# Two row blocks to a chunk of the latents' product, and a peer query for each of the first two heads in tile 0

### What does this kernel compute?

```python
h = h + hybrid_mixer(rms_norm(h, g1), w_in, ...)            # proj = xn @ w_in; c_q, c_kv, k_r, conv_in = split(proj)
h = h + memory_cross_attention(rms_norm(h, g2), mem, ...)
hn = rms_norm(h, g3)
q = (hn @ w_peer_query).reshape(B, S, 8, 2, 128)
sub_scores = einsum('bshpd,hpnd->bshpn', q, peer_sub_keys)
top_s, top_i = top_k(sub_scores, 16)                        # 16 of 128 keys, twice
best_s, best_pos = top_k(top_s[..., 0, :, None] + top_s[..., 1, None, :], 16)
expert_idx = take_along_axis(cand_i, best_pos)
a = gelu(einsum('thkd,td->thk', peer_u[expert_idx], hn))
h = h + einsum('thk,thkd->td', a * softmax(best_s), peer_v[expert_idx])
out = rms_norm(h, g4)
```

### What does the change do?

The latents' product takes two blocks of 128 weight rows in one chunk, in all tiles: four chunks of 256 x 416 in place of eight of 128 x 416, at four places of the schedule in place of eight. In tile 0 `peer_00` is split by head into `peer_a` and `peer_b`, products of 256 columns with four chunks of 256 x 256 each; each is copied, transposed, scored and saved by itself, and head 0's choice waits for `peer_a`'s scores alone. `peer_01` goes to another bank, and the loads of constants that are placed by a chunk's number are placed four numbers earlier.

```diff
-           "peer_00": ("w_peer_query", 0, 512), "peer_01": ("w_peer_query", 512, 512),
+           "peer_a": ("w_peer_query", 0, 256), "peer_b": ("w_peer_query", 256, 256), "peer_01": ("w_peer_query", 512, 512),
...
+PAIRED = {"latent", "peer_a", "peer_b"}
+def chunks_of(which):
+    return KT // 2 if which in PAIRED else KT
...
-         + gemm("peer_00", 0, 4) + [("turn", "expert_gain"), ("peer_row",)] + gemm("peer_00", 4) + [("quarter_copy", 0)] + gemm("peer_01", 0, 1)
-         + [("turn", "peer_00"), ("keep", "peer_00")] + gemm("peer_01", 1, 2) + [("quarter_scores", 0), ("quarter_save", 0)]
-         + gemm("peer_01", 2) + [("quarter_copy", 1), ("turn", "peer_01"), ("keep", "peer_01"), ("quarter_scores", 1),
-                               ("quarter_save", 1)]
+         + gemm("peer_a", 0, 3) + [("turn", "expert_gain"), ("peer_row",)] + gemm("peer_a", 3) + [("early_copy", 0)]
+         + gemm("peer_b", 0, 2) + [("turn", "peer_a"), ("keep", "peer_a")] + gemm("peer_b", 2, 3)
+         + [("early_scores", 0), ("early_save", 0)] + gemm("peer_b", 3) + [("early_copy", 1)] + gemm("peer_01", 0, 2)
+         + [("turn", "peer_b"), ("keep", "peer_b")] + gemm("peer_01", 2, 3) + [("early_scores", 1), ("early_save", 1)]
+         + gemm("peer_01", 3) + [("early_copy", 2), ("turn", "peer_01"), ("keep", "peer_01"), ("early_scores", 2),
+                                 ("early_save", 2)]
...
-                  *chunks("latent", 3, 3, 4, 4, 5, 5, 6, 6),
+                  *chunks("latent", 3, 4, 5, 6),
...
-                sp.dma_start(wring[:, place(n), 0:cols], dram[name][k * P:(k + 1) * P, col:col + cols]) \
-                  .then_inc(w_landed[place(n)], 16)
+                if which in PAIRED:
+                    sp.dma_start(wring[:, place(n), 0:2 * cols].rearrange("p (a c) -> p a c", a=2),
+                                 dram[name][2 * k * P:2 * (k + 1) * P, col:col + cols]
+                                 .rearrange("(a p) c -> p a c", p=P)).then_inc(w_landed[place(n)], 16)
+                else:
+                    sp.dma_start(wring[:, place(n), 0:cols], dram[name][k * P:(k + 1) * P, col:col + cols]) \
+                      .then_inc(w_landed[place(n)], 16)
...
             def sub_topk(t, first, many, hop):
                 if hop == 0:
-                    dve.wait_ge(sub_saved, of_tile(t, 4, first // 2 + 1))
+                    dve.wait_ge(sub_saved, first + 1 if (t, first) in ((0, 0), (0, 1))
+                                else scores_number(t, first // 2 + 1))
...
                 if which == "latent":
-                    last = pe.matmul(latent_bank(t)[:, 0:LATENT], tb[:, k, :], wring[:, place(n), 0:LATENT],
-                                     start=start, stop=stop)
+                    for a in range(2):
+                        last = pe.matmul(latent_bank(t)[:, 0:LATENT], tb[:, 2 * k + a, :],
+                                         wring[:, place(n), a * LATENT:(a + 1) * LATENT],
+                                         start=start and a == 0, stop=stop and a == 1)
...
-                elif which in ("peer_00", "peer_01"):
-                    last = pe.matmul(g[:, int(which == "peer_01"), :], ta[:, k, :], wring[:, place(n), 0:512],
-                                     start=start, stop=stop)
+                elif which in ("peer_a", "peer_b"):
+                    for a in range(2):
+                        last = pe.matmul(g[:, int(which == "peer_b"), 0:256], ta[:, 2 * k + a, :],
+                                         wring[:, place(n), a * 256:(a + 1) * 256],
+                                         start=start and a == 0, stop=stop and a == 1)
+                elif which == "peer_01":
+                    last = pe.matmul(g[:, 2, :], ta[:, k, :], wring[:, place(n), 0:512], start=start, stop=stop)
```

More of the change, by code:

```diff
@@ L42 @@
            "mem_out": ("w_mem_out", 0, 1024), "peer_0": ("w_peer_query", 0, 1024),
-           "peer_00": ("w_peer_query", 0, 512), "peer_01": ("w_peer_query", 512, 512),
+           "peer_a": ("w_peer_query", 0, 256), "peer_b": ("w_peer_query", 256, 256), "peer_01": ("w_peer_query", 512, 512),
            "peer_1": ("w_peer_query", 1024, 1024)}
 TURNS = {"latents": 1, "conv": 1, "q": 2, "k": 2, "attention": 1, "mem_input": 2, "mem_query": 2,
-         "mem_probs": 2, "mem_output": 2, "peer_input": 2, "peer_0": 2, "peer_1": 2, "peer_00": 1, "peer_01": 1, "memory_keys": 4, "expert_gain": 2,
+         "mem_probs": 2, "mem_output": 2, "peer_input": 2, "peer_0": 2, "peer_1": 2, "peer_a": 1, "peer_b": 1, "peer_01": 1, "memory_keys": 4, "expert_gain": 2,
          "final_gain": 2, "x": 2}
@@ L60, in pairs, with gemm @@
     return [divmod(i, TAPS) for i in range(batch * TAP_BATCH, (batch + 1) * TAP_BATCH)]
-def gemm(which, first=0, end=KT):
-    return [("times", which, k) for k in range(first, end)]
+PAIRED = {"latent", "peer_a", "peer_b"}
+def chunks_of(which):
+    return KT // 2 if which in PAIRED else KT
+def gemm(which, first=0, end=None):
+    return [("times", which, k) for k in range(first, chunks_of(which) if end is None else end)]
 def choice(first, many=2):
@@ L255 @@
 BANK_NUMBER, BANK_AT, BANK_AFTER = bank_order()
-SECOND_BANK = {"latent": "x", "mem_query": "mem_input", "mem_out": "mem_output", "peer_0": "peer_input", "peer_00": "peer_input"}
+SECOND_BANK = {"latent": "x", "mem_query": "mem_input", "mem_out": "mem_output", "peer_0": "peer_input", "peer_a": "peer_input"}
 GAINS = [(t, args[0]) for t, name, *args in PROGRAM if name == "gain"]
@@ L467, in build @@
         pq_saved = sem("peer_query_saved")
-        pq_quarter = sem("peer_query_quarter_saved")
+        pq_early = sem("peer_query_of_first_heads_saved")
         sub_ready = sem("sub_scores_ready")
@@ L526, in chunk_landed, with scores_number, early_bank @@
             return w_landed[place(n)], 16 * (n // WRING + 1)
+        def scores_number(t, banks):
+            return of_tile(t, 4, banks) + (1 if t or banks > 1 else 0)
+        def early_bank(part):
+            return g[:, 3, :] if part == 2 else g[:, part, 256:512]
         def gain_number(t, what):
@@ L531, in used_all @@
         def used_all(t, which):
-            return w_used, CHUNK_NUMBER[t, which, KT - 1] + 1
+            return w_used, CHUNK_NUMBER[t, which, chunks_of(which) - 1] + 1
         def bank_filled(t, what, n=0):
@@ L612, in _ @@
             sp.dma_start(tb[:, :, :], dram["xT"]).then_inc(x_landed, 16)
-            inputs_at = {chunks_before(t, ("mem_add",) if t else ("quarter_copy", 1)) + WRING: t + 1
+            inputs_at = {chunks_before(t, ("mem_add",) if t else ("early_copy", 2)) + WRING: t + 1
                          for t in range(TILES - 1)}
             for n in range(len(CHUNKS)):
-                if n == 2:
+                if n == 1:
                     inputs(0)
@@ L622, in _ @@
                         (latent_g[:, Q_RANK:], dram["kv_latent_g"].to_broadcast([P, KV_RANK]))])
+                if n == KT:
+                    constants("memory_t", [(memkv_gT[:, :], dram["memkv_gT"]), (memn_t, dram["memT"])])
                 if n == KT + 4:
-                    constants("memory_t", [(memkv_gT[:, :], dram["memkv_gT"]), (memn_t, dram["memT"])])
-                if n == 2 * KT:
                     constants("mask", [(mask[:, :], dram["mask"][LAST * P:, :])])
@@ L630, in _ @@
                         (conv_wT[:, :, :], dram["conv_wT"]), (conv_p[:, :, :], dram["conv_p"])])
-                if n == 2 * KT + 4:
+                if n == 2 * KT:
                     constants("memory", [
@@ L634, in _ @@
                         (mem_row, dram["mem"].rearrange("(m p) d -> p m d", p=P))])
-                if n == 5 * KT:
+                if n == 5 * KT - 4:
                     constants("experts", [
@@ L796, in keep @@
                     dst = {"mem_query": tb, "mem_probs": tb, "mem_output": ta, "peer_0": qp_t, "peer_1": qp_t,
-                           "peer_00": qp_t, "peer_01": qp_t[:, 4:8, :]}[what]
+                           "peer_a": qp_t, "peer_b": qp_t[:, 2:4, :], "peer_01": qp_t[:, 4:8, :]}[what]
+                    many = 2 if what in ("peer_a", "peer_b") else 4
                     for n in range(TURNS[what]):
-                        drain(t, what, n, dst[:, 4 * n:4 * n + 4, :])
+                        drain(t, what, n, dst[:, 4 * n:4 * n + many, :], blocks=many)
             def tap_diagonals(t, b):
@@ L873, in peer_copy, with early_copy, early_save @@
                 act.activation(row_b[:, :], g01, ACT.Copy, scale=rinv[:, 3:4]).then_inc(pq_saved, 1)
-            def quarter_copy(t, n):
+            def early_copy(t, part):
                 act.wait_ge(*expert_row(t))
-                act.wait_ge(*used_all(t, f"peer_0{n}"))
-                act.activation(row_b[:, n * 512:(n + 1) * 512], g[:, n, :], ACT.Copy, scale=rinv[:, 3:4]) \
-                   .then_inc(pq_saved if n else pq_quarter, 1)
+                act.wait_ge(*used_all(t, ("peer_a", "peer_b", "peer_01")[part]))
+                at = (0, 256, 512)[part]
```

(47 more changed lines are left out.)

### What does the profiler show before the change?

The page is one execution under the profiler, slowest core; times in us unless marked ns, Lnnn a source line. Parts: engine busy times, 40 slices in busy tenths (PEclk is TensorE's granted clock), DMA queues, the critical chain, the costliest instruction groups (busy, mean ns, idle before and its releaser), DMA issues.

```text
span 1732.9 us, 14732 instructions
## 1 busy us (share of the span) xinstructions
PE 1301.4 (75%) x3836; PEld 638.2 (37%) x3836; DVE 1276.2 (74%) x2688; ACT 679.2 (39%) x1923; POOL 1035.3 (60%) x1031
## 2 busy tenths in 40 slices
PE   7999788977777677978777678987778755555655
PEld 3445335633433334643333333653333311111111
DVE  1912789887757878978755878979665998988776
ACT  1322438652422336953422244964413232122112
POOL 0000467776655657776655657777566677777773
PEclk9999999989989899998999888998998987687678
DMA  9366999999999999999999999999999999999996
GB/s 328 121 222 212 344 409 409 409 409 409 409 409 409 405 389 409 409 407 409 410 409 409 409 369 409 408 392 409 409 409 409 409 402 409 409 409 409 409 409 275
DMA packets 188740, 663.62 MB, mean 383 GB/s; under 512 B 22385, under 2 KB 27889, under 8 KB 188401
## 3 DMA queue, kind: packets, MB, share of 16 engines
q0 software_dynamic: 147456, 536.94, 78.0%
q1 hardware_dynamic: 40624, 123.91, 19.1%
q10 hardware_dynamic: 576, 1.84, 0.3%
HBM read 660.50 MB, written 2.10 MB: 382 GB/s over the span
## 4 chain that ended last, share of the span: by engine, by line
DMA 39%; PE 22%; POOL 12%; DVE 11%; issue 8%; ACT 7%; SPq 0%; DVEq 0%; ACTq 0%; POOLq 0%
DMA ring<-in_peer_v,idx 30%; POOL ring L673 12%; PE acc L1611 7%; DMA ring<-in_peer_u,idx 7%; PE g L1423 4%; DVE ring L1277 4%; ACT arena L808 2%; DVE y L1294 2%; PE g L1414 2%; DMA wring<-in_w_in 2%; PE acc L1414 2%; PE tp L1352 1%; PE g L1407 1%; PE g L1403 1%; PE tp L1547 1%
## 5 line engine op out<-in xcount | busy, mean ns | idle before, releaser
L1611 PE MATMUL acc<-ring,diag 128*128 128x512 f32 x1024 | 614.2, 731 | 339.0 <-DMA ring<-in_peer_v,idx 314.8
L673 POOL DMA_INDIRECT ring<-in_peer_u,idx x512 | 509.6, 995 | 377.1 <-DVE idx L1243 195.0
L673 POOL DMA_INDIRECT ring<-in_peer_v,idx x512 | 525.2, 1026 | 298.8 <-PE acc L1611 146.3
L1277 DVE CUSTOM_DVE_ANT_0 ring<-ring,g 128x1024 f32<-128x1024 f32 x500 | 603.3, 1214 | 64.5 <-DMA ring<-in_peer_u,idx 61.6
L1611 PEld LDWEIGHTS acc<-ring,diag 128*128 128x128 f32 x1024 | 208.0, 222 | 653.9 <-issue 581.3
L1294 DVE SCALAR_TENSOR_TENSOR y<-ring,weight,y 128x1024 f32<-128x1024 f32 x196 | 251.5, 1283 | 170.9 <-DMA ring<-in_peer_v,idx 157.6
L907 ACT ACTIVATE gelu_a<-a_all 128x2 f32<-128x2 f32 x256 | 51.6, 201 | 649.5 <-DVE a_all L1277 648.6
L1423 PE MATMUL g<-wring,ta 128*128 128x512 f32 x608 | 288.0, 616 | 9.0 <-ACT ta L823 6.5
L1423 PEld LDWEIGHTS g<-wring,ta 128*128 128x128 f32 x608 | 121.1, 202 | 164.5 <-issue 149.7
L808 ACT ACTIVATE arena<-ident,conv_wT 128x128 f32<-128x128 f32 x372 | 116.7, 388 | 33.4 <-PE tp L1547 32.9
L910 ACT ACTIVATE weight<-gate,gelu_a 128x1 f32<-128x1 f32 x512 | 123.0, 287 | 8.4
(11 more groups left out here) (219 smaller groups left out, 1123.3 us busy)
## 6 DMA issues: line engine op xcount, KB each, us to landing
wring<-in_w_peer_query SPq DMA_DIRECT2D x56, 512.0 KB, 6.9
wring<-in_w_mix_out SPq DMA_DIRECT2D x32, 512.0 KB, 6.8
wring<-in_w_mem_q SPq DMA_DIRECT2D x32, 512.0 KB, 7.2
wring<-in_w_mem_out SPq DMA_DIRECT2D x32, 512.0 KB, 6.8
wring<-in_w_in SPq DMA_DIRECT2D x27, 512.0 KB, 7.5
wring<-in_w_mem_kv SPq DMA_DIRECT2D x16, 512.0 KB, 4.6
ring<-in_peer_u,idx POOLq DMA_INDIRECT x512, 12.9
ring<-in_peer_v,idx POOLq DMA_INDIRECT x512, 12.8
```

The lines of the kernel that those rows point to most:

```text
L673: pool.indirect_dma_start(ring[:, number % RING, :], None, dram[table], bass.IndirectOffsetOnAxis(ap=idx[:, t % 2, s:s + 1], axis=0)) \
L1277: dve.tensor_tensor_reduce(out=ring[:, number % RING, :], in0=ring[:, number % RING, :], in1=row_of(t) if in_sbuf else g23, scale=1.0, sca ...
L1611: ins = pe.matmul(acc[:, b * 512:(b + 1) * 512], diag[:, n % DIAGS, :], ring[:, number % RING, b * 512:(b + 1) * 512], start=beat == 0, st ...
```

### How long did it take before?

| what | value |
|---|---|
| time, median of 3 runs | 1733.69 us (1732.42 to 1735.53) |
| the profiled execution's own time | 1734.66 us |
| its span | 1732.9 us |
| TensorE busy | 1301.4 us (75%) |
| VectorE busy | 1276.2 us (74%) |
| ScalarE busy | 679.2 us (39%) |
| GpSimd busy | 1035.3 us (60%) |
| DMA moved | 663.62 MB, mean 383 GB/s |
| of it gathered expert rows | 536.94 MB |
| GB/s in slices 1 to 6 of 40 (43.3 us each) | 328, 121, 222, 212, 344, 409 |
| GB/s in slices 15, 18, 24, 27 | 389, 407, 369, 392 |
| GB/s in most other slices | 409 |

### Faster or slower?

The kernel needs nearly the same time, 0.23% less.

Over 19 runs each, the changed kernel took 1729.48 us (1728.0 to 1732.39) and the kernel before 1733.45 us (1731.11 to 1739.39): a ratio of 0.9977, 95% interval [0.9971, 0.9984], 4.0 us less. The profiled execution of the changed kernel was its longest one (1732.39 us, span 1730.6), that of before took 1734.66 (span 1732.9), so the two traces differ by 2.3 us where the medians differ by 4.0.

What follows compares the result with a forecast made beforehand. From the first gather on, the DMA queues were taken to bound the kernel, most slices moving 409 GB/s. The terms 1 + 1.5 + 3 = 5.5 us gave 1728 us, 8 times in 10 between 1721.5 and 1733.5.

Steps and rivals of the forecast that it cites:

- 1 us from tile 0's first product: Tile 0's latents: the ring holds all their weights, the queues fill at 10 to 15 us, memory weights come about 1 us sooner.
- 1.5 us from the earlier first gather: Tile 0's peer query: head 0's scores come about 4 us sooner, and the early gathers truly fill about 1.5 us of it.
- 3 us from the stalls of tiles 1 to 3: Latents of tiles 2 and 3: double chunks end TensorE's weight stall; of 1.4 and 2.3 us lost, 3 us is taken.
- The warning in the same step: Before the first gather, queues are already 0.87 and 0.99 busy with weights of heads 4 to 7, which early gathers push back.
- tile 1's stall: Latents of tile 1: the stall lies where the queues are full, so removing it gives nothing.
- The way to the other side: Slow 1 KB packets, late weights of heads 4 to 7 and a stall moved into the projection: 1736 us; chance of slower 0.06.

### Why was the prediction right on the time, and its three terms were not?

The forecast was 1728 us, 5.5 us less, as a sum of three terms: 1 us from tile 0's first product, 1.5 us from the earlier first gather, 3 us from the stalls of tiles 1 to 3. Measured were 1729.48 us, 4.0 us less (ratio 0.9977, 95% interval 0.9971 to 0.9984), inside the range and on the side that was forecast. That the sum came out near is luck: the first term measured 3.2 us and not 1, the other two nothing, and the errors cancelled.

The main cause of the 4.0 us is the latents' product of tile 0. With its chunks paired in tile 0 and nothing else changed, the kernel took 1729.74 us against 1732.94, 3.2 us less; with the pairs in all tiles it took the same 1729.74 us. The other 0.8 us are within the intervals of the two comparisons. The five places of the weight ring held five of the product's eight blocks; now they hold all eight and a chunk of the projection, which go out at once, and the queues, 307 GB/s from 5 to 15 us before, move 375 with the pairs in tile 0 alone. That the requests ahead are needed was shown by the same large chunks with their requests held until no block went sooner than in the kernel before (some went later): 1736.77 us against 1733.40, slower than the kernel before. After that product TensorE works through tile 0 in a chain with hardly a wait, so the lead of 3.1 us in the trace is still there at the peer query (161.46 us against 164.53), and the first sum of gathered rows comes 4.3 us sooner (205.21 us against 209.49), and the full queues from then on carry it to the end. It is the whole chain that must come sooner: with the peer query split and the latents left alone the first gather left at the same time as with the pairs in tile 0 (184.75 us and 184.68), but the first sum of gathered rows stood at 211.70 us, and nothing was gained.

- "About 1 us from the first product": the mechanism, queues filled by requests ahead, was right, and the term was mis-sized; it measured 3.2 us. The forecast looked only at one window (a share of 0.88 from 10 to 15 us; 0.12 of 5 us is 0.6 us), and it left the clock out. The memory's product started 1.8 us sooner on average over the profiles (31.99 against 33.82 us, the kernel with its requests held left out); a further 1.3 us lay in the granted clock, which fell to 0.50 (the level of 1.2 GHz) in the first matmuls of that product in all three profiles with eight chunks and in one of five with pairs. Four matmuls that took 3.37 us with the fall took 1.96 without. That the pairs make the fall rarer is likely and not shown.
- "About 1.5 us of the 4 us by which the first gather leaves sooner": the step that failed is that part of the 4 us would be filled and kept. The lead itself was there: with the change the first gather left 6.08 us sooner, of which 1.64 us came from earlier steps of tile 0 and 4.4 from the split. The warning in the same step, that the queues are already busy with the weights of heads 4 to 7, was given nearly two thirds of the lead; the runs took all of it. The split alone took 1734.27 us against 1732.94 (ratio 1.0006, 0.9998 to 1.0015). In its trace TensorE waited 2.79 us in one piece for those weights, where the kernel before waited 0.99 and 0.56 us, and came to its first sum of gathered rows at 211.70 us instead of 209.49, so GpSimd stood waiting for free places of the ring. And the changed kernel with its first gather held back by about 4 us took 1729.70 us, as without.
- "3 us from the stalls of tiles 1 to 3": wrong. The stalls went as described: the wait of 5.03 us before tile 2's latents is gone, and GpSimd's wait beside it fell from 7.87 to 2.40 us. But with the pairs in tiles 1 to 3 alone the kernel took 1733.17 us against 1733.40 (ratio 0.9998, 0.9989 to 1.0007). The step that failed is the conversion of a dip in GB/s into time: it took two dips of one trace (353 and 313 GB/s) for the price of the stalls beside them, and held that what the queues move sooner stays moved. With the peer query split alone, tile 2's latents waited 4.43 us for weights and GpSimd 7.36 us beside them, and the queues moved 410, 410 and 397 GB/s from 600 to 630 us: a stall of nearly the same size with hardly a dip. With the pairs in tiles 1 to 3 the rate fell to 348 and 358 GB/s in two windows between 700 and 740 us where it had been 402 or more; with the pairs in tile 0 alone, which left the stall in place, it fell there too (381 and 359 GB/s). So that later fall comes without the removal of the stall too, and what brings it stays open. That tile 1's stall gives nothing was said, and all three together gave nothing.
- The way to the other side, 1736 us through 1 KB packets that load slowly: it did not come. The two new products ran without a wait for weights in the trace (1734.27 us with the split alone is at most 2.6 us above the kernel before by the interval, and zero is in it). Nor did the stall move into the projection: in tile 2 its matmuls waited for no weights. The part of that warning that was real is the weights of heads 4 to 7 falling behind the gathers.

### What carries over to other kernels?

Before the DMA queues are full, what matters is how many bytes are requested ahead of the engine that waits; a ring of buffers counts places, so narrow chunks waste it, and two to a place can be a cheap prefetch (3.2 us here). Once the queues are full, an earlier start of one stream can push another back, as here: ask whose bytes stand behind it, and who waits for those. And a dip in the rate beside a wait, in one trace, is not yet the price of that wait: look at the same place in the traces of other kernels that have the wait too, and follow the trace on for some tens of microseconds. A run with that part alone tells it quickly.

### What did the runs show of the hardware that was not expected?

- TensorE fell to its low level (granted clock 0.50) after an idle stretch of about 2.0 us (waiting for the memory's weights in tile 0) in four profiles of eight, and not in the other four, with the same idle time to within 0.08 us. The fall cost 1.7 us in the next eight matmuls of 512 columns (5.21 against 3.51 us).
- Products of 256 columns cost TensorE hardly more by the column than those of 512: twelve matmuls in 2.86 us against eight of 512 in 3.70.
- The gathers leave GpSimd 1.24 us apart at the least, 512 KB each, and that is 422 GB/s: hardly above the 409 GB/s of the full queues. Where the weights pause and a few issues take 1.4 to 2 us, the rate falls below 409 with GpSimd never idle for long, as in 240 to 250 us with the heads split alone (323 GB/s). That GpSimd paces the gathers in such windows was argued from these rows and not tested.
